# A causal depthwise convolution on TensorE: column tiles of 128x32 in float32 instead of a division over four engines

## The chip, the cores and the metric

The kernel runs as one program on the 8 cores of one Trainium2 chip (two dies of four). The metric is the device time of the slowest core in microseconds. The cores don't talk to each other; each has its own slice of the sequence and all the weights.

## What is computed

One inference step of a two-layer encoder. Layer 0 has a convolution module and a SwiGLU FFN, layer 1 sliding-window attention and a SwiGLU FFN. The change touches the convolution of layer 0 alone:

```python
def conv_tail(g_ext, w_dw, b_dw, ln_g, ln_b, w_pw2, b_pw2):
    c = lax.conv_general_dilated(
        g_ext, w_dw[:, None, :].astype(g_ext.dtype), window_strides=(1,), padding='VALID',
        dimension_numbers=('NWC', 'WIO', 'NWC'), feature_group_count=D_MODEL) + b_dw
    c = jax.nn.silu(layer_norm(c, ln_g, ln_b))
    return c @ w_pw2 + b_pw2
```

`g_ext` is the gated output of the first pointwise product, 30 earlier frames and then the sequence; there are 1024 channels and 31 taps, so c[t] is the sum over k of w_dw[k] * g_ext[t + k], channel by channel. All data are float32, and the prompt has 1024 frames (128 for each core, and a halo of 128 + 30), the sample 32.

## The kernel before

Channels lie on the 128 partitions in KD = 8 tiles, frames on the free axis: NE = 286 with the halo of the convolution, NT = 256 behind it. A weight tile is 128x1024 float32 (512 KB). SP loads it into one of 5 `raw` buffers (`load`, L605), ScalarE rounds it to fp32r (`whi`, `hi`, L630), VectorE makes the rest (`wlo`, `low`, L878), and TensorE multiplies high and low parts in three products (`proj`, L322). Each tile is prepared five places ahead of its use (AHEAD = 5), and a `raw` buffer is loaded anew when `low` has read it.

The stage around the change is one loop over the channel tiles c = 0 to 7, written out in the same way on each engine, with semaphores between. TensorE computes the gate projection g of c, the projection a of c, and then the taps of tile c - 1 (`taps`, L453); the results go round four PSUM banks. VectorE multiplies g by the norm factor `rs` (L892), ScalarE takes the sigmoid (L697), GpSimd masks it (L1218), VectorE makes `gx` out of a and the sigmoid (L949), and GpSimd adds the carried state to 30 columns (L1224, semaphore `gx_whole`). From there on tile c can be convolved.

The 31 taps are divided. ScalarE multiplies the first 10 (`products`, L683), which GpSimd adds up in `accp` (L1213). VectorE does 12 in two PSUM accumulators (`conv`, L916 and L920). TensorE does 9 (12 in the last tile; ScalarE and GpSimd have 3 there) as float32 matmuls with a diagonal 128x128 matrix for each tap, which ScalarE makes out of the identity (`diagonals`, L692; matmul L461). VectorE's `merge` (L930, L933, L935) adds the three parts and the bias into `cc`. It comes two tiles later in VectorE's order.

After the loop TensorE multiplies `cc` of all tiles by a matrix of 1/1024 for the mean of the LayerNorm (L479, two passes for each tile), VectorE subtracts it (L960), ScalarE squares, TensorE sums the squares (L486), ScalarE makes the inverse root (L734, L736), and the second pointwise product (`p2`) follows. The small matmuls of L451 (`spin`) compute nothing that is used.

In layer 1 the scores of attention (L506 to L508 and L515 to L517) use 64 rows of the array: a head's 64 dimensions lie on the lower or the upper half of the partitions. The loop over the halves s is the outer one.

Of the kernel before, what the change touches and what calls it, by code (L numbers as in the profile page):

```python
# [11 lines left out]
P = 128  # L12
D = 1024
# [38 lines left out]
C_DW = 82  # L52
C_MASK = C_DW + KD * TAPS
# [32 lines left out]
NPOOL, NPE = 10, 9  # L86
NDVE = TAPS - NPOOL - NPE

NPOOL_LAST, NPE_LAST = 3, 12

def by_pool(c):
    return NPOOL if c < KD - 1 else NPOOL_LAST

def by_pe(c):
    return NPE if c < KD - 1 else NPE_LAST
# [29 lines left out]
def build(nc):  # L127
# [4 lines left out]
    w_d = dram("w_d", [NW, P, D])  # L132
    small_d = dram("small_d", [P, NSMALL])
# [11 lines left out]
    with ExitStack() as ctx:  # L145
# [44 lines left out]
        with ExitStack() as c:  # L190
            sg = [sb(f"sg{i}", [P, NE], F32, c) for i in range(2)]
            ta = sb("ta", [P, NE], F32, c)
            prod = [sb(f"prod{i}", [P, NT], F32, c) for i in range(4)]
            accp = [sb(f"accp{i}", [P, NT], F32, c) for i in range(2)]

            ylf = prod
            diag = sb("diag", [P, NPE_LAST, P], F32, c)
# [10 lines left out]
        sb("s_room", [P, 8 * (2 * P + 1) + 16 * P])  # L208
# [42 lines left out]
        x_part, y_part, q_sum, xn_ready, diag_ready = (sem(n) for n in ("x_part", "y_part", "q_sum", "xn_ready", "diag_ready"))  # L251
        sig_ready, sig_masked, gx_ready, gx_whole = (sem(n) for n in ("sig_ready", "sig_masked", "gx_ready", "gx_whole"))
        prod_ready, padd, tap_done, c_part, c_sum = (sem(n) for n in ("prod_ready", "padd", "tap_done", "c_part", "c_sum"))
# [57 lines left out]
        def _(pe):  # L311
# [292 lines left out]
        def _(sp):  # L604
# [10 lines left out]
            for n in range(1, NW):  # L615
# [5 lines left out]
                load(n)  # L621
            for d in range(KD):
# [6 lines left out]
        def _(act):  # L629
# [40 lines left out]
            def products(c, t0, t1):  # L670
                for t in range(t0, t1):
                    if t == 0:
                        act.wait_ge(gx_whole, c + 1)
                        if c >= 2:

                            act.wait_ge(c_part, c - 1)
                        dst = accp[c % 2]
                    else:
                        r = c * (NPOOL - 1) + t - 1
                        if r >= 4:  # L680
                            act.wait_ge(padd, r - 3)
                        dst = prod[r % 4]
                    nc.scalar.activation(dst[:], gx[:, c, t:t + NT], ACT.Copy, scale=col(C_DW + TAPS * c + t)  # L683
                                         ).then_inc(prod_ready, 1)

            def diagonals(c, i0, i1):
                if c and i0 == 0:

                    full(act, ("cv", c - 1))
                n = by_pe(c)  # L690
                for i in range(i0, i1):
                    nc.scalar.activation(diag[:, i, :], ident[:], ACT.Copy, scale=col(C_DW + TAPS * (c + 1) - n + i)  # L692
                                         ).then_inc(diag_ready, 1)

            for c in range(KD):
# [6 lines left out]
                if c < KD - 1:  # L702
                    if c:
                        products(c - 1, NPOOL // 2, NPOOL)
                    diagonals(c, 0, NPE)
                else:

                    i1 = NPE_LAST // 3
                    diagonals(c, 0, i1)
                    for t in range(NPOOL // 2, NPOOL):  # L710
                        products(c - 1, t, t + 1)
                        i0, i1 = i1, min(i1 + 2, NPE_LAST)
                        diagonals(c, i0, i1)
                    diagonals(c, i1, NPE_LAST)
# [6 lines left out]
            products(KD - 1, 0, by_pool(KD - 1))  # L721

# [154 lines left out]
        def _(dve):  # L877
# [27 lines left out]
            taps = [0]  # L905

            def conv(c, q0, q1):

                X = [ps[:, 4 + 2 * (c % 2) + z, 0:NT] for z in range(2)]
                for q in range(q0, min(q1, TAPS - by_pe(c) - by_pool(c))):  # L910
                    t = by_pool(c) + q
                    src, w = gx[:, c, t:t + NT], col(C_DW + TAPS * c + t)
                    if q == 0:
                        dve.wait_ge(gx_whole, c + 1)
                    if q < 2:
                        ins = nc.vector.tensor_scalar(X[q], src, w, None, ALU.mult)  # L916
                    else:

                        dve.wait_ge(tap_done, taps[0] - 1)
                        ins = nc.vector.scalar_tensor_tensor(X[q % 2], src, w, X[q % 2], ALU.mult, ALU.add)  # L920
                    ins.then_inc(tap_done, 1)
                    taps[0] += 1

            def merge(c):

                X = [ps[:, 4 + 2 * (c % 2) + z, 0:NT] for z in range(2)]
                dve.wait_ge(padd, c * (NPOOL - 1) + by_pool(c) - 1)
                full(dve, ("cv", c))
                dve.wait_ge(tap_done, sum(TAPS - by_pe(i) - by_pool(i) for i in range(c + 1)))
                nc.vector.scalar_tensor_tensor(cc[:, c, :], X[0], col(C_BDW + c), accp[c % 2][:], ALU.add, ALU.add  # L930
                                               ).then_inc(c_part, 1)
                dve.wait_ge(c_part, c + 1)
                nc.vector.tensor_tensor(cc[:, c, :], X[1], cc[:, c, :], ALU.add).then_inc(c_sum, 1)  # L933
                dve.wait_ge(c_sum, c + 1)
                nc.vector.tensor_tensor(cc[:, c, :], ps[:, bank(("cv", c)), 0:NT], cc[:, c, :], ALU.add  # L935
                                        ).then_inc(free(("cv", c)), 1)

            for c in range(KD):
# [3 lines left out]
                if c < KD - 1:  # L942
                    low(N_AT["g", c] + AHEAD)
                if c:
                    conv(c - 1, 0, NDVE // 3)
# [7 lines left out]
                if c:  # L953
                    conv(c - 1, NDVE // 3, TAPS)
# [381 lines left out]
```

## Time and profile before

| | us |
|---|---|
| median of 3 runs | 565.66 (565.11 to 584.41) |
| the profiled execution | 569.23 |
| its span, slowest core (3) | 567.4 |
| spans of the 8 cores | 558.7 to 567.4 |

| engine | busy us | share of the span |
|---|---|---|
| TensorE, matmuls | 536.4 | 95% |
| TensorE, weight loads | 522.2 | 92% |
| VectorE | 429.3 | 76% |
| ScalarE | 345.4 | 61% |
| GpSimd | 79.9 | 14% |

The profile names engines PE (matmuls), PEld (weight loads), DVE (VectorE), ACT (ScalarE), POOL (GpSimd) and SP. Times are microseconds from the span's start, durations of single instructions nanoseconds. L12 is line 12 of the kernel. The end of a matmul is modelled, and matmuls are pipelined, so a record lasts longer than the step from one start to the next. A float32 matmul shows as two records with a weight load each (two passes). "128*128 128x256" is the rows and columns of the array and the moving operand. In square brackets stands idle time ahead of an instruction, and what ended it. The convolution stage lies between about 20 and 112 us.

### The profile page before, as it was taken

The numbers are of one execution on the slowest core, as the hardware profiler recorded it, in microseconds if no ns is written. First come the engines' busy times: TensorE is split into PE (matmuls) and PEld (weight loads), VectorE is DVE, ScalarE is ACT, GpSimd is POOL, SyncE is SP. The second block draws the span as 40 slices with busy tenths as digits, with TensorE's granted clock in tenths as the row PEclk, the third lists the DMA queues.
The fourth block names the chain that finished last, engine by engine and source line by source line (L and its number), as shares of the span: only waits on it lengthen the run. The fifth ranks groups of instructions, "written<-read, shape, count | busy, mean of one in ns | idle before, by whom it ended". The sixth has DMA issues, their size and how long they took to land.

```text
span 567.4 us, 10464 instructions; the slowest of 8 cores (558.7 to 567.4 us)
## 1 busy us (share of the span) xinstructions
PE 536.4 (95%) x4082; PEld 522.2 (92%) x4082; DVE 429.3 (76%) x774; ACT 345.4 (61%) x627; POOL 79.9 (14%) x103
## 2 busy tenths in 40 slices
PE   2999998889999999999999999988899999999998
PEld 1999987679899999999999999967899999999997
DVE  3789989987877676767555556996878999998663
ACT  5888788686654444444544446884457676667550
POOL 2167877401200000000001110000020000000000
PEclk9999999899999999999999999997999999999999
DMA  8843232622787666666555677500482888778770
GB/s 219 284 125 113 80 106 76 60 88 76 217 222 192 185 187 186 187 186 183 186 183 164 188 238 246 160 3 0 153 293 84 266 287 265 255 256 257 252 225 18
DMA packets 30769, 98.63 MB, mean 174 GB/s; under 512 B 5488, under 2 KB 7280, under 8 KB 30592
## 3 DMA queue, kind: packets, MB, share of 16 engines
q1 hardware_dynamic: 29152, 94.36, 54.6%
q10 hardware_dynamic: 1568, 3.59, 2.9%
q8 instruction: 33, 0.54, 0.4%
q14 instruction: 16, 0.13, 0.1%
HBM read 96.71 MB, written 1.43 MB: 173 GB/s over the span
## 4 chain that ended last, share of the span: by engine, by line
PE 75%; DVE 8%; ACT 7%; POOL 5%; issue 4%; DMA 2%; SPq 0%; POOLq 0%; DVEq 0%
PE ps L320 69%; POOL accp L1213 5%; ACT diag L692 2%; PE ps L451 2%; DMA x<-x_d 2%; DVE ps L920 2%; ACT prod L683 1%; DVE sco L1120 1%; DVE wlo L882 1%; PE ps L400 1%; ACT whi L636 1%; DVE ptl L1135 1%; PE ps L530 1%; ACT sg L697 1%; ACT accp L683 1%
## 5 line engine op out<-in xcount | busy, mean ns | idle before, releaser
L882 DVE TENSOR_TENSOR wlo<-raw,whi 128x1024 fp32r<-128x1024 f32 x176 | 219.0, 1248 | 70.2 <-ACT whi L636 69.7
L320 PE MATMUL ps<-xhl,whi 128*128 128x256 f32 (+3 forms) x1440 | 251.4, 307 | 13.0 <-ACT whi L636 10.3
L636 ACT ACTIVATE whi<-raw 128x1024 fp32r<-128x1024 f32 x176 | 185.1, 1055 | 124.8 <-PE ps L320 120.4
L320 PEld LDWEIGHTS ps<-xhl,whi 128*128 128x128 f32 x1440 | 210.4, 190 | 16.4 <-issue 10.5
L320 PE MATMUL ps<-xhl,wlo 128*128 128x160 f32 (+3 forms) x928 | 173.4, 266 | 0.0
L320 PEld LDWEIGHTS ps<-xhl,wlo 128*128 128x128 f32 x928 | 147.5, 192 | 0.0
L320 PE MATMUL ps<-hid,whi 128*128 128x256 f32 (+1 forms) x528 | 108.1, 303 | 0.0
L320 PE MATMUL ps<-hid,wlo 128*128 128x256 f32 (+1 forms) x352 | 91.7, 260 | 0.0
L320 PEld LDWEIGHTS ps<-hid,whi 128*128 128x128 f32 x528 | 87.1, 189 | 0.0
L320 PEld LDWEIGHTS ps<-hid,wlo 128*128 128x128 f32 x352 | 66.8, 190 | 0.0
L1213 POOL TENSOR_TENSOR accp<-accp,prod 128x256 f32<-128x256 f32 x65 | 50.8, 781 | 16.7 <-ACT prod L683 10.0
L1201 POOL TENSOR_TENSOR ssum<-sq 128x572 f32<-128x572 f32 (+3 forms) x4 | 6.0, 1508 | 273.0 <-ACT sq L778 156.5
L461 PE MATMUL ps<-gx,diag 128*128 128x256 f32 x150 | 35.4, 391 | 5.5 <-POOL gx L1224 4.1
L461 PEld LDWEIGHTS ps<-gx,diag 128*128 128x128 f32 x150 | 28.8, 196 | 10.4 <-issue 6.4
L683 ACT ACTIVATE prod<-gx,small 128x256 f32<-128x256 f32 x65 | 29.6, 498 | 11.5 <-POOL accp L1213 11.5
L920 DVE SCALAR_TENSOR_TENSOR ps<-gx,small,ps 128x256 f32<-128x256 f32 x84 | 34.2, 480 | 0.0
L892 DVE TENSOR_TENSOR t<-ps,rs 128x256 f32<-128x256 f32 x44 | 18.7, 424 | 11.1 <-PE ps L320 8.5
L692 ACT ACTIVATE diag<-ident,small 128x128 f32<-128x128 f32 x75 | 23.1, 387 | 0.0
L1026 DVE TENSOR_REDUCE t<-ps 128x160 f32<-128x320 f32 x44 | 21.3, 484 | 0.6 <-PE ps L320 0.6
L765 ACT ACTIVATE hid<-af 128x256 fp32r<-128x256 f32 (+1 forms) x44 | 16.3, 370 | 8.3 <-DVE af L1013 7.8
L1013 DVE TENSOR_TENSOR af<-sl,t 128x256 f32<-128x256 f32 (+1 forms) x44 | 16.5, 376 | 4.9 <-DVE t L1026 0.5
L451 PE MATMUL ps<-ident 128*128 128x128 f32 x118 | 16.2, 296 | 2.8 <-DVE mn L1120 2.8
(147 smaller groups left out, 529.1 us busy)
## 6 DMA issues: line engine op xcount, KB each, us to landing
raw<-w_d SPq DMA_DIRECT2D x176, 512.0 KB, 4.5
bias<-bias_d ACTq DMA_DIRECT2D x1, 2048.0 KB, 10.0
x<-x_d SPq DMA_DIRECT2D x4, 286.0 KB, 8.7
y_d<-x SPq DMA_DIRECT2D x8, 80.0 KB, 2.3
small<-small_d ACTq DMA_DIRECT2D x1, 374.0 KB, 6.5
sbias<-sbias_d ACTq DMA_DIRECT2D x1, 320.0 KB, 10.2
conv_d<-gx SPq DMA_DIRECT2D x2, 120.0 KB, 12.0
k_d<-kraw ACTq DMA_DIRECT2D x1, 160.0 KB, 2.3
```

The source lines that it names most:

```text
L320: return nc.tensor.matmul(o, w[:, wc], src, start=start, stop=stop)
L451: nc.tensor.matmul(ps[:, 4, 0:P], ident[:], ident[:], start=True, stop=True)
L461: ins = nc.tensor.matmul(ps[:, b, 0:NT], diag[:, i, :], gx[:, c, t:t + NT], start=(i == 0), stop=(i == n - 1))
L636: nc.scalar.activation(whi[wslot(n)][:], raw[n % RAW][:], ACT.Copy).then_inc(w_hi, 1)
L683: nc.scalar.activation(dst[:], gx[:, c, t:t + NT], ACT.Copy, scale=col(C_DW + TAPS * c + t)).then_inc(prod_ready, 1)
L692: nc.scalar.activation(diag[:, i, :], ident[:], ACT.Copy, scale=col(C_DW + TAPS * (c + 1) - n + i)).then_inc(diag_ready, 1)
L882: nc.vector.tensor_tensor(wlo[wslot(n)][:], raw[n % RAW][:], f(whi[wslot(n)][:]), ALU.subtract).then_inc(w_lo, 1)
L892: nc.vector.tensor_tensor(dst, ps[:, bank(key), 0:n], rs[:, c0:c0 + n], ALU.mult).then_inc(free(key), 1)
L920: ins = nc.vector.scalar_tensor_tensor(X[q % 2], src, w, X[q % 2], ALU.mult, ALU.add)
L1013: nc.vector.tensor_tensor(af[ft % 2][:, 0:n], sl[ft % 2][:, 0:n], t2[ft % 2][:, 0:n], ALU.mult).then_inc(a_ready, 1)
L1026: nc.vector.tensor_reduce(dst, both, mybir.AxisListType.X, ALU.add).then_inc(free(key), 1)
L1213: nc.gpsimd.tensor_tensor(accp[c % 2][:], accp[c % 2][:], prod[r % 4][:], ALU.add).then_inc(padd, 1)
```

## The change

All 31 taps go to TensorE. The array is used as four column tiles of 128 rows and 32 columns (Q = 32). Column tile g makes the 32 channels g of the channel tile, in PSUM partitions 32g to 32g + 31. Its 128 rows hold four copies of the signal of these 32 channels, copy z shifted by z frames (`xs`, SHIFTS = 4). A 128x32 weight then applies four taps at once, and TURNS = 8 of them, each 4 frames further on, cover the 31 taps (the last one has 96 rows). The weights are laid out on the host (`dw_d`, 512 KB for each channel tile) and loaded by SP into two buffers.

The 16 copies of a tile, each from 32 partitions to 32 others, are made by VectorE (10, `spread`) and ScalarE (6, `shifted`). `merge` is one addition of the bias. ScalarE's products and diagonals, GpSimd's additions and VectorE's taps are gone, and `small` gets smaller by 248 columns. In VectorE's order `low` of the last two tiles of the loop now stands in it instead of behind the LayerNorm's sums, and for the last tile the copies come ahead of the second of them.

```diff
             def taps(c):
 
                 b = take(("cv", c))
-                pe.wait_ge(gx_whole, c + 1)
-                n = by_pe(c)
-                for i in range(n):
-                    t = TAPS - n + i
-                    pe.wait_ge(diag_ready, NPE * c + i + 1)
-                    ins = nc.tensor.matmul(ps[:, b, 0:NT], diag[:, i, :], gx[:, c, t:t + NT], start=(i == 0), stop=(i == n - 1))
+                pe.wait_ge(dw_in[c % 2], 16 * (c // 2 + 1))
+                pe.wait_ge(xs_dve, len(BY_DVE) * (c + 1))
+                pe.wait_ge(xs_act, len(BY_ACT) * (c + 1))
+                for u in range(TURNS):
+                    r = slice(0, Q * left(u))
+                    for g in range(QUADS):
+                        ins = nc.tensor.matmul(ps[Q * g:Q * (g + 1), b, 0:NT], dw[c % 2][r, g, u, :],
+                                               xs[c % 2][r, g, SHIFTS * u:SHIFTS * u + NT], start=(u == 0), stop=(u == TURNS - 1))
                 ins.then_inc(t_full, 1)
...
+        def shifted(c, g, z):
+
+            n = NT + SHIFTS * max(u for u in range(TURNS) if left(u) > z)
+            return xs[c % 2][Q * z:Q * (z + 1), g, 0:n], gx[Q * g:Q * (g + 1), c, z:z + n]
...
                 load(n)
+                if n in (2, 4):
+                    k = n // 2 - 1
+                    sp.dma_start(dw[k][:].rearrange("p g u m -> p (g u m)"), dw_d[k]).then_inc(dw_in[k], 16)
+                c = (n - 2 * AHEAD - 1) // 2
+                if n == 2 * c + 2 * AHEAD + 1 and 2 <= c < KD:
+                    full(sp, ("cv", c - 2))
+                    sp.dma_start(dw[c % 2][:].rearrange("p g u m -> p (g u m)"), dw_d[c]).then_inc(dw_in[c % 2], 16)
...
                 hi(N_AT["g", c] + AHEAD)
-                if c:
-                    products(c - 1, 0, NPOOL // 2)
                 hi(N_AT["a", c] + AHEAD)
...
+                if c >= 2:
+                    full(act, ("cv", c - 2))
+                act.wait_ge(gx_whole, c + 1)
+                for g, z in BY_ACT:
+                    dst, src = shifted(c, g, z)
+                    nc.scalar.activation(dst, src, ACT.Copy).then_inc(xs_act, 1)
...
+            def spread(c):
+
+                if c >= 2:
+                    full(dve, ("cv", c - 2))
+                dve.wait_ge(gx_whole, c + 1)
+                for g, z in BY_DVE:
+                    dst, src = shifted(c, g, z)
+                    nc.vector.tensor_copy(dst, src).then_inc(xs_dve, 1)
...
+                nc.vector.tensor_scalar(cc[:, c, :], ps[:, bank(("cv", c)), 0:NT], col(C_BDW + c), None, ALU.add
                                         ).then_inc(free(("cv", c)), 1)
...
+                if c == KD - 1:
+                    spread(c)
+                low(N_AT["a", c] + AHEAD)
                 if c < KD - 1:
-                    low(N_AT["a", c] + AHEAD)
-                if c:
-                    conv(c - 1, NDVE // 3, TAPS)
-            conv(KD - 1, 0, TAPS)
+                    spread(c)
```

VectorE's order for tile c = 2, from the sigmoid's input to the end of its turn. Before:

```order
L892 TENSOR_TENSOR sg<-ps,rs 128x286
L930 SCALAR_TENSOR_TENSOR cc<-ps,small,accp 128x256
L933 TENSOR_TENSOR cc<-ps,cc 128x256
L935 TENSOR_TENSOR cc<-ps,cc 128x256
L882 TENSOR_TENSOR wlo<-raw,whi 128x1024
L916 TENSOR_SCALAR ps<-gx,small 128x256 x2
L920 SCALAR_TENSOR_TENSOR ps<-gx,small,ps 128x256 x2
L892 TENSOR_TENSOR ta<-ps,rs 128x286
L949 SCALAR_TENSOR_TENSOR gx<-ta,small,sg 128x286
L882 TENSOR_TENSOR wlo<-raw,whi 128x1024
L920 SCALAR_TENSOR_TENSOR ps<-gx,small,ps 128x256 x8
```

And now, in the same place:

```order
L871 TENSOR_TENSOR sg<-ps,rs 128x286
L896 TENSOR_SCALAR cc<-ps,small 128x256
L861 TENSOR_TENSOR wlo<-raw,whi 128x1024
L871 TENSOR_TENSOR ta<-ps,rs 128x286
L909 SCALAR_TENSOR_TENSOR gx<-ta,small,sg 128x286
L861 TENSOR_TENSOR wlo<-raw,whi 128x1024
L891 COPY xs<-gx 32x284 x3
L891 COPY xs<-gx 32x280
L891 COPY xs<-gx 32x284 x3
L891 COPY xs<-gx 32x280
L891 COPY xs<-gx 32x284 x2
```

The taps on tile c - 1, which stood on both sides of the second projection, are replaced by ten copies of tile c itself, behind the second split.

The start of SP's queue now (raw tiles, and dw for the taps); before, the 23 loads of raw tiles stood there without a break:

```order
L617 DMA raw<-w_d 128x1024
L622 DMA x<-x_d 128x572 x3
L617 DMA raw<-w_d 128x1024 x2
L632 DMA dw<-dw_d 128x1024
L617 DMA raw<-w_d 128x1024 x2
L632 DMA dw<-dw_d 128x1024
L617 DMA raw<-w_d 128x1024 x11
L636 DMA dw<-dw_d 128x1024
```

The first two dw loads have moved in between raw tiles 2 and 3 and between 4 and 5; the others follow after every second raw tile from 15 on.

## Rows read from the trace of the kernel before

**Rows 1.** The page: engine, busy us, share of the span, instructions.

```profile
PE 536.4 (95%) x4082; PEld 522.2 (92%) x4082; DVE 429.3 (76%) x774; ACT 345.4 (61%) x627; POOL 79.9 (14%) x103
```

**Rows 2.** Windows, first and last of six: busy, clock, DMA share, GB/s.

```profile
30.02:40.20 10.18, 10.18 (x69) 9.70 (x68) 9.22 (x18) 8.43 (x22) 8.31 (x11) 1.00 0.54 146
...
82.10:93.30 11.20, 10.58 (x66) 9.66 (x67) 10.22 (x21) 9.26 (x23) 8.74 (x11) 1.00 0.33 96
```

**Rows 3.** Timeline of PE: start us, us, line, operation, operands, records.

```profile
30.02 4.05 PE L461 MATMUL ps<-gx,diag 128*128 128x256 f32 x18
...
37.05 2.25 PE L320 MATMUL ps<-xhl,whi 128*128 128x286 f32 x16
...
40.18 4.05 PE L461 MATMUL ps<-gx,diag 128*128 128x256 f32 x18
```

**Rows 4.** Chain that ended last, one block: start us, us, engine, tile, line.

```profile
69.16 0.74 POOL accp L1213
...
69.93 0.51 ACT prod L683
70.44 2.22 ACT diag L692 x8
```

**Rows 5.** Timeline, all engines, end of the convolution stage.

```profile
98.73 0.45 DVE L892 TENSOR_TENSOR ta<-ps,rs 128x286 f32<-128x286 f32 x1
...
101.21 0.24 POOL L1224 TENSOR_TENSOR gx<-gx,small 128x30 f32<-128x30 f32 x1
...
101.55 6.80 PE L461 MATMUL ps<-gx,diag 128*128 128x256 f32 x24 [4.11 <-POOL gx L1224]
...
108.19 3.19 PE L479 MATMUL ps<-cc,ones_d 128*128 128x256 f32 x14
...
111.87 0.70 PE L479 MATMUL ps<-cc,ones_d 128*128 128x256 f32 x2 [0.50 <-DVE cc L935]
...
116.61 2.35 DVE L882 TENSOR_TENSOR wlo<-raw,whi 128x1024 fp32r<-128x1024 f32 x2
```

**Rows 6.** Timeline of PE in attention's scores: larger unit, then the small one.

```profile
361.09 0.24 PE L320 MATMUL ps<-xhl,wlo 128*128 128x160 f32 x1
361.26 0.38 PE L506 MATMUL ps<-kh,qh 64*128 64x256 f32 x1
...
361.61 0.38 PE L506 MATMUL ps<-kh,qh 64*128 64x256 f32 x2
...
373.22 0.28 PE L516 MATMUL ps<-skl,qsh 64*128 64x160 f32 x2
373.32 0.28 PE L517 MATMUL ps<-skh,qsl 64*128 64x160 f32 x2
```

**Rows 7.** Line 534, weight loads: ns min/median/max, first and last start, forms.

```profile
L534 PEld LDWEIGHTS ps<-ident,sco x8: 97/120/142, 382.2 to 398.6; 128*128 128x128 f32 x4, 128*32 128x32 f32 x4
```

**Rows 8.** Groups from 28.8 to 96: busy us, mean ns, idle before.

```profile
L882 DVE TENSOR_TENSOR wlo<-raw,whi 128x1024 fp32r<-128x1024 f32 x12 | 17.8, 1487 | 1.6 <-ACT whi L636 1.6
...
L949 DVE SCALAR_TENSOR_TENSOR gx<-ta,small,sg 128x286 f32<-128x286 f32 x6 | 3.9, 642 | 0.6
```

**Rows 9.** Timeline, all engines, start of the kernel.

```profile
7.32 0.17 DVE L896 TENSOR_SCALAR nsink<-small 128x20 f32<-128x20 f32 x1
...
16.24 1.06 ACT L636 ACTIVATE whi<-raw 128x1024 fp32r<-128x1024 f32 x1 [0.64 <-DMA raw<-w_d]
...
17.70 1.06 ACT L636 ACTIVATE whi<-raw 128x1024 fp32r<-128x1024 f32 x1 [0.40 <-DMA raw<-w_d]
...
20.82 0.50 ACT L655 ACTIVATE rs<-ps,eps 128x286 f32<-128x286 f32 x1 [0.64 <-PE ps L404]
...
26.32 0.52 DVE L949 SCALAR_TENSOR_TENSOR gx<-ta,small,sg 128x286 f32<-128x286 f32 x1
26.76 1.22 DVE L882 TENSOR_TENSOR wlo<-raw,whi 128x1024 fp32r<-128x1024 f32 x1
```

**Rows 10.** Line 1224, all its instructions: ns min/median/max, first and last start.

```profile
L1224 POOL TENSOR_TENSOR gx<-gx,small x8: 243/1217/1226, 26.9 to 101.2; 128x30 f32<-128x30 f32 x8
```

More of the change, by code:

```diff
@@ L82, with left @@
 AHEAD = SPLIT
[L86 to L97, printed above, removed]
+Q = 32
+QUADS = 4
+SHIFTS = 4
+TURNS = (TAPS + SHIFTS - 1) // SHIFTS
+NX = SHIFTS * (TURNS - 1) + NT
+def left(turn):
+    return min(SHIFTS, TAPS - SHIFTS * turn)
+BY_DVE = [(g, z) for g in range(QUADS) for z in range(SHIFTS)][:10]
+BY_ACT = [(g, z) for g in range(QUADS) for z in range(SHIFTS)][10:]
 UNITS = [("own", 0), ("own", 1), ("smp", 0), ("own", 2), ("own", 3), ("smp", 1)]
@@ L180, in build @@
             cc = sb("cc", [P, KD, NT], F32, c)
+            dw = [sb(f"dw{i}", [P, QUADS, TURNS, Q], F32, c) for i in range(2)]
         with ExitStack() as c:
@@ L192, in build @@
             ta = sb("ta", [P, NE], F32, c)
[L193 to L197, printed above, removed]
+            ylf = [sb(f"ylf{i}", [P, NT], F32, c) for i in range(4)]
+            xs = [sb(f"xs{i}", [P, QUADS, NX], F32, c) for i in range(2)]
         with ExitStack() as c:
@@ L250, in build @@
             "xh_ready", "xl_ready", "sq_ready", "ss_ready", "rs_ready"))
-        x_part, y_part, q_sum, xn_ready, diag_ready = (sem(n) for n in ("x_part", "y_part", "q_sum", "xn_ready", "diag_ready"))
+        x_part, y_part, q_sum, xn_ready = (sem(n) for n in ("x_part", "y_part", "q_sum", "xn_ready"))
+        xs_dve, xs_act, dw_in = sem("xs_dve"), sem("xs_act"), [sem(f"dw_in{i}") for i in range(2)]
         sig_ready, sig_masked, gx_ready, gx_whole = (sem(n) for n in ("sig_ready", "sig_masked", "gx_ready", "gx_whole"))
-        prod_ready, padd, tap_done, c_part, c_sum = (sem(n) for n in ("prod_ready", "padd", "tap_done", "c_part", "c_sum"))
         c_mid, c_sq, c_pair, lnr_ready, z_ready, y_tmp, yh_ready, yl_ready = (sem(n) for n in (
@@ L668, in _ @@
             nc.scalar.preload_act_table_set("sigmoid_and_others")
[L670 to L693, printed above, removed]
             for c in range(KD):
@@ L698, in _ @@
                 hi(N_AT["g", c] + AHEAD)
-                if c:
-                    products(c - 1, 0, NPOOL // 2)
                 hi(N_AT["a", c] + AHEAD)
-                if c < KD - 1:
-                    if c:
[L704 to L714, printed above, removed]
+                if c >= 2:
[4 more added lines that the diff above has]
+                    nc.scalar.activation(dst, src, ACT.Copy).then_inc(xs_act, 1)
             act.dma_start(sbias[:], sbias_d).then_inc(bias_in, 16)
@@ L941, in _ @@
                     merge(c - 2)
-                if c < KD - 1:
-                    low(N_AT["g", c] + AHEAD)
+                low(N_AT["g", c] + AHEAD)
                 if c:
-                    conv(c - 1, 0, NDVE // 3)
+                    dve.wait_ge(gx_ready, c)
                 times_rs(ta[:], ("a", c), NE)
@@ L965, in _ @@
                 nc.vector.tensor_tensor(sqf[:, 2 * j, 0:NT], sqf[:, 2 * j, 0:NT], sqf[:, 2 * j + 1, 0:NT], ALU.add).then_inc(c_pair, 1)
-            low(N_AT["g", KD - 1] + AHEAD)
-            low(N_AT["a", KD - 1] + AHEAD)
             dve.wait_ge(lnr_ready, 1)
@@ L1205, in _ @@
             pool.wait_ge(small_in, 16)
-            def adds(c, t0, t1):
-                for t in range(t0, t1):
-                    r = c * (NPOOL - 1) + t - 1
-                    pool.wait_ge(prod_ready, c * NPOOL + t + 1)
-                    if t > 1:
-                        pool.wait_ge(padd, r)
-                    nc.gpsimd.tensor_tensor(accp[c % 2][:], accp[c % 2][:], prod[r % 4][:], ALU.add).then_inc(padd, 1)
             for c in range(KD):
@@ L1219, in _ @@
                                         ).then_inc(sig_masked, 1)
-                if c:
-                    adds(c - 1, 1, NPOOL // 2)
                 pool.wait_ge(gx_ready, c + 1)
@@ L1225, in _ @@
                                         small[:, C_ST + PAD * c:C_ST + PAD * (c + 1)], ALU.add).then_inc(gx_whole, 1)
-                if c:
-                    adds(c - 1, NPOOL // 2, NPOOL)
-            adds(KD - 1, 1, by_pool(KD - 1))
             for e in range(1, 4):
@@ L1317 @@
         small = np.concatenate(par + [mask, state.reshape(P, KD * PAD), sinks, ssinks], axis=1)
-        m = {"x_d": xe, "w_d": tiles, "small_d": small, "bias_d": bias, "sbias_d": sbias, "ck_d": ck, "cv_d": cv}
+        m = {"x_d": xe, "w_d": tiles, "dw_d": dw, "small_d": small, "bias_d": bias, "sbias_d": sbias, "ck_d": ck, "cv_d": cv}
         maps.append({n: np.ascontiguousarray(v, dtype=f32) for n, v in m.items()})
```

40 lines of the change are left out of this document (9 added, 31 removed).

## The prediction

> **What bounds the kernel now.** I read the page first, then the windows by block, the timeline of TensorE, the chain, and last the end of the stage. The page says that TensorE is busy 95% of the span [rows 1]; a share of busy time does not tell which engine sets the pace of one stage. The windows do: a block is one channel tile, two projections and the taps of the tile before, and the first of six blocks takes 10.18 us, the last 11.20 [rows 2]. TensorE's work in a block is 48 projection matmuls (24 of them from 37.05 to 40.18, 0.1305 each) = 6.26 us, and 9 taps that the trace shows as 18 passes in 4.05 us. The last pass's record is 0.38, so 17 steps take 3.67, 0.215 each; 18 of them 3.87. Together 10.1 us [rows 3]. So the first blocks run at TensorE's pace and the last ones at another, which the chain of waits gives to GpSimd's adds and ScalarE's products and diagonals [rows 4]. At the end the kernel waits for VectorE alone: the last projection is scaled at 98.73, gx is whole at 101.45, TensorE's last passes run up to 108.2 or so, 14 passes of the LayerNorm mean follow, and VectorE's taps and sums hold its last pair back to 111.87 [rows 5]. This last pair is my yardstick, since the code behind it is unchanged but for two splits of weights.
>
> The profiled execution has a span of 567.4 us and took 569.23; the median of the runs is 565.66. I work out a difference on the profiled one and take it off the median. About 2% (11.3 us) is what a measurement of this kernel can tell from no change.
>
> **TensorE's new taps.** Removed per block: 18 passes over 128 columns of the array. Added: 32 matmuls, 64 passes of the same 256 float32 elements, each over 32 of its columns. One after another they take 64 x 0.215 = 13.8 us; four side by side, 16 x 0.215 = 3.44 us. Which of them holds decides everything, and no column tiles that follow each other stand in this trace. The nearest rows are attention's scores, which use 64 of the array's 128 rows. There matmuls of the two row halves lie side by side: in the small unit two at 373.22 and two at 373.32, though in the program all three of one half stand ahead of the three of the other. In the larger unit (six and six) the second half joins at 361.61, with the fourth matmul, when three of the first half still wait [rows 6]. Column tiles in this program order need just that: while four passes run, three in between wait for their own tile. Two loads with their matmuls in 0.10 us are 0.050 a pair, and 64 pairs in 3.44 us need 0.054. A load of 32 columns is shorter than one of 128 (97 against 142 ns) [rows 7], so the loads don't forbid it. From whole-array matmuls to half arrays a step of 0.17 us is seen (361.09 to 361.26) where steps of 0.10 are usual; I allow 0.1 at each such change, two a block. With 0.26 for a pace a little under the ideal: 3.44 + 0.2 + 0.26 = 3.9 us, against 3.87 now. The ends are 3.45 and 13.8. I take the low side because the nearest rows show tiles of different places overlap in full.
>
> The Trainium skill's page "TensorE: Matmul & The Clock Gate", section "Part 3: Packing small matmuls — row/col tiling", has three column tiles at 2.38 times the speed of one. Four at that efficiency would be about 4.3 us a tile by an estimate from that page, and the sum below would end 2.8 us later.
>
> **The copies.** VectorE loses 12 taps a block, its three-step merge becomes one step, and it gets 10 copies of 32 partitions x 284 elements. No such copy is in the trace. Nearest rows: gx has two inputs and takes 0.64 [rows 8]; a product of 286 elements out of PSUM takes 0.45 [rows 5]; the small one of 20 elements takes 0.17 [rows 9]. A copy has one input and no PSUM side; I take 0.33, with 0.2 and 0.64 as ends: 3.3 us for ten (2.0 to 6.4). VectorE's block is then 0.45 + 0.42 (merge) + 2 x 1.49 + 0.45 + 0.64 + 3.3 = 8.2 us, under TensorE's 10.2: hidden, save in the first and the last tile. ScalarE loses 10 products and 9 diagonals and gets 6 copies, each at most a product's 0.51 [rows 4]: 3.1 us beside VectorE's 3.3. GpSimd keeps a mask and a sum of up to 1.23 us [rows 10], so the pace of 11.2 us goes.
>
> **The start.** Two new loads of 512 KB stand in SP's queue ahead of raw tiles 3 and 5. ScalarE waits there for raw tiles (0.64, then 0.40 us) and gets one every 1.46 us [rows 9]. Tiles 3 and 4 come that much later; the wait of 0.64 ahead of the first Ln takes up part, so rs is 0.8 us late. gx of tile 0 then ends at 26.84 + 0.8 = 27.64, the split behind it at 28.9, the ten copies at 32.2. TensorE starts its first taps at 30.02 now [rows 3] and will at 32.3: a cost of 2.3 us. The later dw loads wait for taps that are done by then, and find the DMA engines busy for a share of 0.33 to 0.54 [rows 2]. I cost them at nothing: each is asked for about a block ahead of its taps.
>
> **The sum.** First taps 32.3; six blocks of 6.26 + 3.9 = 61.0: the last projection ends at 93.3. Then 0.45 + 0.52 for gx, 0.7 for GpSimd's sum (0.24 to 1.23) [rows 5, 10], 3.3 of copies and 0.3 of gaps = 5.3: the last taps start at 98.6, behind those of tile 6 (3.9 us), which end at 97.2. Taps 3.9: 102.5. Then 14 passes of the mean, which ran while VectorE was still adding and now stand behind the taps: 3.0 us. Last pair at 105.5, against 111.87. With T for the taps of a tile, last pair = 78.2 + 7T. Gain 6.4 us, less some 0.2 for a start that meets GpSimd's sum: 6.2. The two splits that leave the tail (2.35 us from 116.61) [rows 5] lie beside ScalarE's Ln and Exp, so they bring nothing, and all behind stays.
> 565.66 - 6.2 = 559.5 us, a span of the slowest core near 561. With T from 3.5 to 4.6 this is 556.7 to 564.4.
>
> **The rivals.**
> 1. More gain: T = 3.45, copies at 0.2, no late start (first taps at 30.1): 30.1 + 58.3 + 4.0 + 3.45 + 3.0 = 98.9, 13.0 us gained, 552.7. The overlap of rows 6 is complete, which speaks for it; against it, every term must be at its low end.
> 2. Slower, by one mechanism: TensorE starts passes strictly in the order of the program, or feeds loads and matmuls no faster than its single stream does. In order, only the second pass of one tile lies beside the first of the next: 32 x 0.215 + 0.2 = 7.1 us; last pair 127.9, 16 later, 581.7. At the projections' 0.1305 a pair, 64 take 8.4: 591. It costs from T = 4.8 on and is slower than 2% from T = 6.4. For it: no single stream in these rows goes under 0.13 a pair. Against: two halves do, and out of order [rows 6].
> 3. Column tiles never lie side by side: T = 13.8, last pair near 175, 629 us. Rows 6 speak against it, but those are row tiles, which read different partitions; column tiles all read the same 128.
> The same page and section of the Trainium skill says that a weight load overlaps running matmuls only when their rows of the array differ, and column tiles share all rows. By that rule loads and matmuls would go in turn, rival 3 or worse. The trace disagrees for the whole array: steps of 0.215 us leave no room for a load of the same 128 rows, and each pass has one [rows 3].
> 4. The copies take 0.64 us: VectorE's block is 11.3 us and sets the pace. The copies of tile 0 end at 35.3, of tile 7 at 35.3 + 79.1 - 1.5 = 112.9, last pair 119.8: 573.6. For it: source and target lie in different partitions, which no row shows.
>
> **How the numbers follow.** Forecast 0.62, rival 1 0.08, rival 4 or a T of 4.6 to 6 0.08, rival 2 0.15, rival 3 0.07. So faster by over 2% 0.08, within 2% 0.70, slower 0.22. The range from 553 to 583 holds the forecast, rival 4, and about half of rivals 1 and 2, some 8 in 10. The forecast's own range is 556 to 565.
>
> **What would show it.** Right: the 64 passes of a tile within 3.5 to 4.6 us, all blocks near 10.2 us, the first taps near 32.3 with VectorE's copies as what they waited for, the last pair of the mean near 105.5, GpSimd gone from the chain. Wrong: a tap stretch of 7 or 14 us, taps that wait for copies in the middle blocks, copies over 0.5 us, ScalarE waiting for raw tiles in the middle, or a lower granted clock between the tap stretches.

## The result, and the profile after

| | before | after |
|---|---|---|
| median of 4 runs, us | 565.77 (565.11 to 584.41) | 582.66 (580.88 to 583.64) |
| the profiled execution | 569.23 | 583.05 |
| its span, slowest core | 567.4 | 581.1 |
| last pair of the LayerNorm mean, slowest core | 111.87 | 128.32 |

The ratio after to before is 1.0278 (95% interval 1.0243 to 1.0312). By the two medians the changed kernel is 16.9 us slower, where the prediction had it 6.2 us faster. All cores show it: their last pairs of the mean start between 126.34 and 128.32. In some executions, such as those at 584.41 here and at 578.06 in experiment 3 and all of experiment 6, part of the cores ran at a lower granted clock and took longer, for a reason that no run here settles, so no reading below rests on these cores or, in experiment 6, on the median and the ratio.

The page of the changed kernel, the busy row, the granted clock in 40 slices, the chain's row by engine and three rows of the transfers:

```profile
PE 533.7 (92%) x4444; PEld 510.0 (88%) x4444; DVE 405.1 (70%) x738; ACT 314.3 (54%) x527; POOL 29.7 (5%) x38
...
PEclk9989999579999999999999999998999999999999
...
PE 83%; DVE 6%; DMA 6%; ACT 2%; issue 1%; SPq 1%; POOL 0%; DVEq 0%
...
raw<-w_d SPq DMA_DIRECT2D x176, 512.0 KB, 4.6
dw<-dw_d SPq DMA_DIRECT2D x8, 512.0 KB, 7.1
...
conv_d<-gx SPq DMA_DIRECT2D x2, 120.0 KB, 14.6
```

Against [rows 1] TensorE is busy for 2.7 us less, and GpSimd for 50 us less. So work did leave, and yet the kernel is slower: TensorE's idle time grew from 31.0 to 47.4 us of the span. The clock has its lowest digit, 5, in slice 8 (102 to 116 us), and a 7 behind it. DMA stands in the chain with 6%, half of it the load of dw. The start and the blocks first, in the timeline of TensorE (start, us, line, operands, records; in brackets the idle time and what ended it):

```profile
31.23 5.35 PE L468 MATMUL ps<-xs,dw 128*32 128x256 f32 x64 [2.23 <-DVE xs L891]
36.51 2.36 PE L326 MATMUL ps<-xhl,whi 128*128 128x286 f32 x16
...
42.98 3.66 PE L468 MATMUL ps<-xs,dw 128*32 128x256 f32 x64
46.57 2.36 PE L326 MATMUL ps<-xhl,whi 128*128 128x286 f32 x16
```

Column tiles do lie side by side. From 42.98 to 46.57 are 3.59 us for 64 passes, 16 x 0.215 = 3.44 and a little more, and a block lasts 10.06 us (36.51 to 46.57). Between 36.51 and 42.98 lie 6.47 us for the 48 projection matmuls, 0.21 above their 6.26; with 3.59 that makes an effective T of 3.80. What VectorE and ScalarE do for it (groups: busy us, mean ns | idle before):

```profile
L695 ACT ACTIVATE xs<-gx 32x284 f32<-32x284 f32 (+1 forms) x48 | 20.9, 436 | 13.8 <-POOL gx L1172 12.8
L891 DVE COPY xs<-gx 32x284 f32<-32x284 f32 x80 | 23.9, 299 | 3.9 <-POOL gx L1172 1.4
```

Ten copies take 3.27 us in the first tile (27.70 to 30.97) and 3.26 in the last, a step of 0.33 each. Up to here the sizes are near those of the forecast. Then the end of the stage, where [rows 5] stood before. First the timeline of all engines:

```profile
93.48 3.66 PE L468 MATMUL ps<-xs,dw 128*32 128x256 f32 x64
...
95.15 3.26 DVE L891 COPY xs<-gx 32x284 f32<-32x284 f32 x10 [0.42 <-POOL gx L1172]
...
119.31 5.95 PE L468 MATMUL ps<-xs,dw 128*32 128x256 f32 x64 [22.17 <-DMA dw<-dw_d]
...
125.19 3.72 PE L487 MATMUL ps<-cc,ones_d 128*128 128x256 f32 x16
```

and SP's queue in the same stretch:

```profile
86.10 0.43 SPq L636 DMA_DIRECT2D dw<-dw_d  x1
95.07 0.62 SPq L627 DMA_DIRECT2D conv_d<-gx  x1
...
96.43 3.59 SPq L617 DMA_DIRECT2D raw<-w_d  x2
100.07 0.78 SPq L636 DMA_DIRECT2D dw<-dw_d  x1
```

The last row is the mean; the last two of its 16 records start at 128.32. The copies of the last tile end at 98.41, and the taps start at 119.31: TensorE waits 22.17 us for the weights of its last taps. The program asks for them behind raw tiles 24 and 25, and those stand behind the two stores of the convolution's state, which wait for the whole of gx. Tile 25 needs a buffer that VectorE's split at 98.44 must free first, and in this tile the split stands behind the copies. The chain of waits has the same steps:

```profile
98.44 1.24 DVE wlo L861
99.69 0.33 SPq L617
...
100.07 19.15 DMA dw<-dw_d
```

So the request comes 1.7 us after the copies end, and the transfer then takes 19.15 us where the median of all dw loads is 7.1. The transfers issued between 92 and 130 us (KB each, median us to landing) show in what company:

```profile
raw<-w_d SPq DMA_DIRECT2D x2, 512.0 KB, 17.3
dw<-dw_d SPq DMA_DIRECT2D x1, 512.0 KB, 19.2
sbias<-sbias_d ACTq DMA_DIRECT2D x1, 320.0 KB, 12.8
conv_d<-gx SPq DMA_DIRECT2D x2, 120.0 KB, 14.6
```

The two stores write 30 columns of 4 bytes for each channel, in pieces of 120 bytes. The kernel before issued them too, at 101.48, but SP's next load stood at 117.85, after the mean, so TensorE waited for nothing that they held up in SP's queue. The same view of the kernel before has the same slow pair:

```profile
conv_d<-gx SPq DMA_DIRECT2D x2, 120.0 KB, 12.0
```

The wait is paid for once more. Windows (us, then busy time and instructions of PE, PEld, DVE, ACT and POOL, granted clock, DMA share, GB/s):

```profile
30.00:36.50 6.50, 5.27 (x64) 3.30 (x64) 4.61 (x9) 2.88 (x5) 1.61 (x2) 0.74 0.34 99
43.00:46.60 3.60, 3.60 (x66) 1.99 (x65) 3.24 (x7) 1.96 (x4) 1.24 (x1) 1.00 0.49 157
...
102.00:119.30 17.30, 0.00 (x0) 0.02 (x1) 0.00 (x0) 0.00 (x0) 0.00 (x0) 0.50 0.82 124
119.30:126.00 6.70, 6.69 (x68) 3.76 (x69) 0.48 (x1) 0.00 (x0) 0.00 (x0) 0.65 0.01 2
```

While TensorE waits its granted clock falls to 0.50, that is 1.2 of 2.4 GHz, and the last taps take 5.95 us instead of 3.66.

### The profile page after: what moved, and what is told of

Same layout as the page of the kernel before. It is cut to its first block, busy times and chain, and to the rows that moved or that the text cites. A ratio compares the mean times of both kernels' runs of the same rounds, so it can differ in the third digit from the quotient of the medians.

```text
span 581.1 us, 10951 instructions; the slowest of 8 cores (571.3 to 581.1 us)
## 1 busy us (share of the span) xinstructions
PE 533.7 (92%) x4444; PEld 510.0 (88%) x4444; DVE 405.1 (70%) x738; ACT 314.3 (54%) x527; POOL 29.7 (5%) x38
## 4 chain that ended last, share of the span: by engine, by line
PE 83%; DVE 6%; DMA 6%; ACT 2%; issue 1%; SPq 1%; POOL 0%; DVEq 0%
PE ps L326 73%; PE ps L468 5%; DMA dw<-dw_d 3%; DMA raw<-w_d 2%; PE ps L457 2%; DVE wlo L861 1%; DVE xs L891 1%; DVE sco L1078 1%; PE ps L487 1%; DVE ptl L1093 1%; ACT whi L651 1%; DVE cc L920 0%; PE ps L584 0%; DVE sco L1088 0%; SPq L617 0%
## 5 line engine op out<-in xcount | busy, mean ns | idle before, releaser
L861 DVE TENSOR_TENSOR wlo<-raw,whi 128x1024 fp32r<-128x1024 f32 x176 | 215.9, 1230 | 79.5 <-ACT whi L651 78.7
L468 PE MATMUL ps<-xs,dw 128*32 128x256 f32 (+1 forms) x512 | 33.3, 418 | 24.5 <-DMA dw<-dw_d 22.2
L468 PEld LDWEIGHTS ps<-xs,dw 128*32 128x32 f32 (+1 forms) x512 | 18.6, 120 | 37.0 <-issue 29.4
L695 ACT ACTIVATE xs<-gx 32x284 f32<-32x284 f32 (+1 forms) x48 | 20.9, 436 | 13.8 <-POOL gx L1172 12.8
L891 DVE COPY xs<-gx 32x284 f32<-32x284 f32 x80 | 23.9, 299 | 3.9 <-POOL gx L1172 1.4
L871 DVE TENSOR_TENSOR t<-ps,rs 128x256 f32<-128x256 f32 x44 | 18.7, 424 | 11.4 <-PE ps L326 9.0
L896 DVE TENSOR_SCALAR cc<-ps,small 128x256 f32<-128x256 f32 x8 | 3.8, 476 | 25.3 <-PE ps L468 25.3
L711 ACT ACTIVATE sq<-cc 128x256 f32<-128x256 f32 x8 | 2.7, 417 | 29.1 <-DVE cc L920 29.1
L738 ACT ACTIVATE sl<-t 128x256 f32<-128x256 f32 (+1 forms) x44 | 16.0, 364 | 4.2 <-DVE t L984 3.8
## 6 DMA issues: line engine op xcount, KB each, us to landing
sbias<-sbias_d ACTq DMA_DIRECT2D x1, 320.0 KB, 12.8
```

The costliest lines, as they stand in the source:

```text
L468: ins = nc.tensor.matmul(ps[Q * g:Q * (g + 1), b, 0:NT], dw[c % 2][r, g, u, :], xs[c % 2][r, g, SHIFTS * u:SHIFTS * u + NT], start=(u == 0 ...
L695: nc.scalar.activation(dst, src, ACT.Copy).then_inc(xs_act, 1)
L738: nc.scalar.activation(sl[ft % 2][:, 0:n], t1[ft % 2][:, 0:n], ACT.Silu).then_inc(sl_ready, 1)
L861: nc.vector.tensor_tensor(wlo[wslot(n)][:], raw[n % RAW][:], f(whi[wslot(n)][:]), ALU.subtract).then_inc(w_lo, 1)
L871: nc.vector.tensor_tensor(dst, ps[:, bank(key), 0:n], rs[:, c0:c0 + n], ALU.mult).then_inc(free(key), 1)
L891: nc.vector.tensor_copy(dst, src).then_inc(xs_dve, 1)
```

## The experiments

The theory: the one late, slow load of dw accounts for the whole loss, and without it the prediction's sum holds. Rivals: the loss has another share in the blocks or the LayerNorm; the load is slow whatever stands ahead of it; it was merely asked for too late. The first four experiments ran on one chip (the kernel before: 567.61, 11 runs), the last four on another (566.49, 7 runs). The ratios are to the kernel before on the same chip.

### 1. The last dw load ahead of the stores

```diff
                 if TAGS[n] == ("G", 0, 0):
+                    full(sp, ("cv", KD - 3))
+                    sp.dma_start(dw[1][:].rearrange("p g u m -> p (g u m)"), dw_d[KD - 1]).then_inc(dw_in[1], 16)
                     sp.wait_ge(gx_whole, KD)
...
-                if n == 2 * c + 2 * AHEAD + 1 and 2 <= c < KD:
+                if n == 2 * c + 2 * AHEAD + 1 and 2 <= c < KD - 1:
```

> The changed kernel with one line moved: the load of dw for channel tile 7 is asked for ahead of the two small stores of gx (conv_d) and the two raw tiles behind them. Theory: the whole loss is TensorE's 22.2 us wait for this load; the column tiles themselves run four side by side. Then the last taps start when the copies end (about 98.5), the last pair of the LayerNorm mean near 105, and the time is 582.7 - 23 = 559 to 560 us, ratio to the kernel before about 0.99. Rival: the added dw traffic or the column tiles slow something else too; then the wait for dw goes but the time stays above 566.

Measured: 559.93 us (559.6 to 561.62), ratio 0.9867 (0.9813 to 0.9921). TensorE at the end, slowest core:

```profile
93.74 3.66 PE L468 MATMUL ps<-xs,dw 128*32 128x256 f32 x64
98.94 3.66 PE L468 MATMUL ps<-xs,dw 128*32 128x256 f32 x64 [1.53 <-DVE xs L893]
```

One transfer moved takes 22.7 us off the changed kernel's median, and the last taps now wait for the copies, as forecast. The last pair stands at 102.8 to 105.65 on the eight cores. So the loss was, to within the measurement, all in that wait and the clock behind it.

### 2. The stores behind the last dw load

```diff
-                if TAGS[n] == ("G", 0, 0):
-                    sp.wait_ge(gx_whole, KD)
-                    sp.dma_start(conv_d[:, :, 0, :], gx[:, :, S0 + TS:S0 + TS + PAD]).then_inc(out_done, 16)
-                    sp.dma_start(conv_d[:, :, 1, :], gx[:, :, NE - PAD:NE]).then_inc(out_done, 16)
...
                     sp.dma_start(dw[c % 2][:].rearrange("p g u m -> p (g u m)"), dw_d[c]).then_inc(dw_in[c % 2], 16)
+                    if c == KD - 1:
+                        sp.wait_ge(gx_whole, KD)
+                        sp.dma_start(conv_d[:, :, 0, :], gx[:, :, S0 + TS:S0 + TS + PAD]).then_inc(out_done, 16)
+                        sp.dma_start(conv_d[:, :, 1, :], gx[:, :, NE - PAD:NE]).then_inc(out_done, 16)
```

> The changed kernel with the two stores of gx moved behind the load of dw for tile 7, which keeps its own place (behind raw tile 25, so it is asked for near 99.7 as now). It tells the late request from the packets ahead of it. Theory: both count, the packets most: the load lands in 5 to 7 us and not in 19, the last taps start near 105 to 107, 12 to 15 us earlier than in the changed kernel: 568 to 571 us. Rival (the late request alone is to blame, and the load needs its 19 us whatever stands ahead): no change, 582 us.

Measured: 572.27 us (570.85 to 574.7), ratio 1.0085 (1.0055 to 1.0115). SP's queue, TensorE, and the transfers from 92 to 130 us:

```profile
94.68 6.31 SPq L617 DMA_DIRECT2D raw<-w_d  x2
101.03 1.25 SPq L631 DMA_DIRECT2D dw<-dw_d  x1
```

```profile
109.58 5.94 PE L468 MATMUL ps<-xs,dw 128*32 128x256 f32 x64 [11.48 <-DMA dw<-dw_d]
```

```profile
raw<-w_d SPq DMA_DIRECT2D x2, 512.0 KB, 4.6
dw<-dw_d SPq DMA_DIRECT2D x1, 512.0 KB, 8.5
sbias<-sbias_d ACTq DMA_DIRECT2D x1, 320.0 KB, 3.9
```

The request is no earlier (101.03), but it lands in 8.5 us instead of 19.15, and the raw tiles in 4.6 instead of 17.3. The wait of 22.17 us thus has three parts: 10.7 us from the stores ahead (the means of the eight cores, 21.5 and 10.8, give the same), 1.5 us for the copies, which is due anyway (experiment 1), and the other 10 or so because the load is asked for only when the copies are done. Of the expectation's two causes both count, but the stores make up half and not most: the load took 8.5 us and not 5 to 7, and the time of 572.27 lies above the 568 to 571 forecast. The rival, no change at all, falls. All eight cores agree: dw lands in 5.6 to 9.5 us instead of 16.8 to 20.3. The load on ScalarE's queue lands sooner too, in 3.3 to 4.5 us instead of 5.8 to 12.8: the stores slow the transfers of both queues, not just those behind them in SP's.

### 3. Start and end moved, with experiment 1's load

Three things more: the first two dw loads both behind raw tile 4, the copies of tile 0 ahead of the second split, and half of the mean's passes between the taps of tiles 6 and 7.

```diff
-                if n in (2, 4):
-                    k = n // 2 - 1
-                    sp.dma_start(dw[k][:].rearrange("p g u m -> p (g u m)"), dw_d[k]).then_inc(dw_in[k], 16)
+                if n == 4:
+                    for k in range(2):
+                        sp.dma_start(dw[k][:].rearrange("p g u m -> p (g u m)"), dw_d[k]).then_inc(dw_in[k], 16)
...
-            taps(KD - 1)
...
+            taps(KD - 1, lambda: (take(("lmean",)), mean_of(0, 4)))
+            ins = mean_of(4, KD)
...
-                if c == KD - 1:
+                if c in (0, KD - 1):
                     spread(c)
```

> As dw7_before_conv_out, and three more moves: dw of tiles 0 and 1 are asked for behind raw tile 4; the copies of tile 0 stand ahead of the second split, as those of tile 7 do; and the first 8 of the 16 passes of the LayerNorm mean run between the taps of tile 6 and of tile 7, in TensorE's wait for the last copies. Theory: TensorE sets the pace of the whole stage, so about 1.5 us at the start and 1.2 us at the end come off dw7_before_conv_out: 556 to 557 us. Rival: VectorE's order sets the pace in the middle, and the early start is lost by tile 3: 558 to 559 us.

Measured: 558.91 us (557.69 to 578.06), ratio 0.9844 (0.9787 to 0.9901), 1.0 us under experiment 1, within the noise of both. The 556 to 557 us of the theory were missed. The rival's number, 558 to 559, was met, but not by its mechanism, VectorE's order. TensorE shows why so little came of it (chain of waits, slowest core), and the transfers between 44 and 53 us with it:

```profile
43.97 6.47 PE ps L326 x48
50.43 1.27 issue
51.71 3.66 PE ps L470 x64
```

```profile
dw<-dw_d SPq DMA_DIRECT2D x1, 512.0 KB, 5.9
```

The start gained about a microsecond (first taps at 29.9 on the mean of the eight cores, 31.1 in experiment 1), and the third tile gave it back (51.7 in both): its dw load is issued at 45.68 and lands 5.9 us later, at 51.6, when the taps could have started at 50.4. The row names no cause ("issue"); that it is this load is read from the times, and in experiment 7, which asks for it earlier, the wait is gone. So the third tile's load is asked for too late as well, and a late start had hidden it. In the changed kernel it shows already on the four cores with the quicker first taps: the taps of tile 2 come 10.8 to 11.2 us behind those of tile 1 there, not 10.06.

### 4. One column tile after the other

The question is whether the fourfold overlap comes from the array alone or from the order of the program as well. With experiment 1's load, the two loops change places:

```diff
-                for u in range(TURNS):
-                    r = slice(0, Q * left(u))
-                    for g in range(QUADS):
+                for g in range(QUADS):
+                    for u in range(TURNS):
+                        r = slice(0, Q * left(u))
```

> As dw7_before_conv_out, with the two loops of the taps exchanged: all 8 turns of column tile 0 stand first, then those of tile 1, 2 and 3. The same 64 passes, only their order differs. If TensorE keeps a queue for each column tile that reaches far ahead, a channel tile still takes about 3.5 us. If it looks only a few matmuls ahead (attention's larger unit let a matmul start past three that wait), tiles overlap only where one ends and the next begins: 12 to 13.8 us for each channel tile, 8 x 9 to 10 us more in all, near 635 us.

Measured: 619.21 us, one run: slower by far, as forecast, but by some 16 us less than the 635. Core 2:

```profile
31.79 11.48 PE L468 MATMUL ps<-xs,dw 128*32 128x256 f32 x64 [1.87 <-DVE xs L893]
43.20 2.36 PE L326 MATMUL ps<-xhl,whi 128*128 128x286 f32 x16
...
49.67 11.50 PE L468 MATMUL ps<-xs,dw 128*32 128x256 f32 x64
```

The same 64 passes take 11.4 us instead of 3.59, a little under the 12 to 13.8 forecast. One by one they would take 64 x 0.215 = 13.8, so each of the three changes of column tile saves some 0.8 us, three or four passes. Read as a mechanism (argued from this number, not shown by a row): a matmul can pass a few that wait for their own tile, not the 15 that wait here. The prediction had leaned on rows 6 for just this, three that wait, and the order of the program keeps it to three.

### 5. All dw loads one block earlier

Two numbers change, nothing else:

```diff
-                c = (n - 2 * AHEAD - 1) // 2
-                if n == 2 * c + 2 * AHEAD + 1 and 2 <= c < KD:
+                c = (n - 2 * AHEAD + 1) // 2
+                if n == 2 * c + 2 * AHEAD - 1 and 2 <= c < KD:
```

> The changed kernel with two numbers changed: dw of tile c is asked for behind raw tile 2c + 9 instead of 2c + 11. So dw of tile 7 stands ahead of the two stores of gx, and dw of tile 2, which TensorE still waits for on some cores (taps of tile 2 start 11.4 us behind those of tile 1 instead of 10.1), comes a block earlier. Theory: the load order is the whole loss; last pair of the mean between 102.5 and 105 on all cores, taps 10.1 us apart throughout, time 559 to 560 us, ratio 0.985. Rival: the order of the loads matters through the raw tiles behind them, which come later now: ScalarE's waits for raw tiles grow and the time stays at 561 to 563.

Measured: 559.13 us (558.07 to 560.1), ratio 0.9883 (0.9846 to 0.992), as the theory had it; the last pair of the mean stands at 102.8 to 104.8. SP's queue and TensorE:

```profile
85.96 0.33 SPq L636 DMA_DIRECT2D dw<-dw_d  x1
93.89 0.63 SPq L627 DMA_DIRECT2D conv_d<-gx  x1
```

```profile
97.48 3.66 PE L468 MATMUL ps<-xs,dw 128*32 128x256 f32 x64 [1.53 <-DVE xs L891]
```

The last dw load is now the one at 85.96, ahead of the stores. This is experiment 1's result by the plainest edit: two numbers in the schedule of one queue were worth 23 us. It moves the loads of tiles 2 to 6 as well, so it alone would not single out the last one; experiment 1 does.

### 6. All sixteen copies on VectorE

On top of experiment 5, to learn how near VectorE is to setting the pace:

```diff
-BY_DVE = [(g, z) for g in range(QUADS) for z in range(SHIFTS)][:10]
-BY_ACT = [(g, z) for g in range(QUADS) for z in range(SHIFTS)][10:]
+BY_DVE = [(g, z) for g in range(QUADS) for z in range(SHIFTS)][:16]
+BY_ACT = [(g, z) for g in range(QUADS) for z in range(SHIFTS)][16:]
...
-                pe.wait_ge(xs_act, len(BY_ACT) * (c + 1))
```

> As dw_one_block_ahead, with all 16 copies of a tile made by VectorE and none by ScalarE. VectorE's block becomes 0.46 + 0.48 + 2 x 1.23 + 0.46 + 0.52 + 16 x 0.33 = 9.7 us with the gaps, against TensorE's 10.07. Theory (TensorE sets the pace, VectorE is hidden but for the first and the last tile): 2.0 us later at the start and 2.0 at the end, 563 to 564 us. Rival (VectorE bounds the block, as my fourth rival had it): blocks of 10.6 us or more, 567 us and above.

Measured: 591.53 us (589.11 to 635.55), ratio 1.0443 (1.0403 to 1.0482). I read core 0 (granted clock 0.985), whose span is 570.0 against 553.7 in experiment 5:

```profile
76.25 3.66 PE L467 MATMUL ps<-xs,dw 128*32 128x256 f32 x64 [0.79 <-DVE xs L890]
...
78.22 1.23 DVE L860 TENSOR_TENSOR wlo<-raw,whi 128x1024 fp32r<-128x1024 f32 x1 [1.24 <-ACT whi L650]
...
81.76 5.26 DVE L890 COPY xs<-gx 32x284 f32<-32x284 f32 x16 [0.20 <-POOL gx L1171]
...
87.17 1.71 PE L467 MATMUL ps<-xs,dw 128*32 128x256 f32 x27 [0.79 <-DVE xs L890]
```

The theory's 563 to 564 us, some 4 more than experiment 5, are missed. On this core the first blocks still take 10.06 to 10.27 us; from 65.33 on they take 10.92, and TensorE waits for copies in each. So the rival is right for the later blocks: they wait for VectorE. But VectorE isn't full: it is busy for 8.88 us of a block. It waits 1.24 us for ScalarE's rounding, which stands behind a sigmoid that needs VectorE's product. That loop of two engines and a sum on GpSimd is 10.92 us long (from the product at 76.13 to the next at 87.05), and the copies are part of it. The 2 us that six more copies add would have fitted by busy time, and they don't by the chain.

The blocks are only 2.8 of the 13.5 us by which this core's mean of the LayerNorm starts later than in experiment 5 (113.81 against 100.33). The first taps start 1.5 us later and the last ones wait 6.33 us for copies instead of 1.53, and behind these longer waits both run slower, 5.95 and 5.79 us instead of 3.66.

### 7. The loads a block earlier, with start and mean moved

Experiment 5 with experiment 3's moves, dw 0 and 1 behind raw tiles 4 and 5 (the copies of tile 0 and the mean as there):

```diff
-                if n in (2, 4):
-                    k = n // 2 - 1
+                if n in (4, 5):
+                    k = n - 4
```

> As dw_one_block_ahead, with dw of tiles 0 and 1 asked for behind raw tiles 4 and 5, the copies of tile 0 ahead of the second split, and half of the mean's passes between the taps of tiles 6 and 7. In mean_and_start_moved TensorE waited 1.3 us for dw of tile 2; that goes. Theory: 1.5 us at the start and 1.2 at the end off dw_one_block_ahead: 556 to 557.5 us. Rival: the wait moves to a raw tile, and it stays at 558.9.

Measured: 555.46 us (554.48 to 555.81), ratio 0.9816 (0.9783 to 0.9848), a little better than the 556 to 557.5 forecast: 11 us under the kernel before on the same chip and 27 under the changed one. Slowest core:

```profile
29.86 3.66 PE L470 MATMUL ps<-xs,dw 128*32 128x256 f32 x64 [0.53 <-DVE xs L895]
...
90.22 3.66 PE L470 MATMUL ps<-xs,dw 128*32 128x256 f32 x64
93.81 1.99 PE L487 MATMUL ps<-cc,ones_d 128*128 128x256 f32 x8
95.74 3.66 PE L470 MATMUL ps<-xs,dw 128*32 128x256 f32 x64
```

From 29.86 to 90.22 are six blocks of 10.06. The idle time ahead of the last taps (1.53 us in experiment 5) is filled with eight passes of the mean, and the last pair comes at 98.78 to 100.93.

### 8. TensorE kept busy ahead of the first taps

Experiment 7, with small matmuls that nobody uses in the gap before the first taps, in case the clock of those taps still costs something:

```diff
                 proj(("a", c), 0, NE, xh, xl)
+                if c == 1:
+                    spin(7)
                 if c:
                     taps(c - 1)
```

> As start_and_mean_moved, with 7 matmuls that compute nothing (the kernel's own warm-up passes) ahead of the taps of tile 0, where TensorE waits for VectorE's copies. In the changed kernel the taps of tile 0 took 4.5 to 5.0 us instead of 3.3 on the cores where TensorE had idled over 2 us and the granted clock had fallen. Theory: those cores gain 1.5 us, the others nothing: 556 us, the same within the measurement. Rival: the copies come early enough in this version, the passes delay the taps by up to 1 us.

Measured: 557.0 us (555.83 to 558.36), ratio 0.9846 (0.981 to 0.9883).

```profile
29.01 1.72 PE L457 MATMUL ps<-ident 128*128 128x128 f32 x14
30.66 3.66 PE L470 MATMUL ps<-xs,dw 128*32 128x256 f32 x64
```

No gain, 1.5 us more if anything, as the rival had it: on the mean of the eight cores the first taps start at 30.3 instead of 29.3. With a gap of 0.5 to 0.6 us the first taps take 3.66 already on every core of experiment 7, so there was nothing left to gain from the clock. The expectation's numbers for the changed kernel were off: its first taps took 4.93 to 5.35 us on four cores and 3.66 on the others, and TensorE had idled for over 2 us on all eight.

## Why the prediction was wrong

- **The step that failed** is in the paragraph on the start: "The later dw loads wait for taps that are done by then, and find the DMA engines busy for a share of 0.33 to 0.54 [rows 2]. I cost them at nothing: each is asked for about a block ahead of its taps." For tiles 2 to 6 that holds only roughly (86.10 for taps at 93.48, 7.4 us), and four cores wait up to 1.1 us in the third tile. For tile 7 it is false: what was costed is the wait in front of the load itself, not what stands ahead of it in SP's queue. There stood two stores that wait for the last gx and slow what follows them, and a raw tile that waits for a split behind the last copies. The term costed at 0 was 22.17 us of wait less the 1.53 for the copies that was due anyway, and 2.3 us of slower taps: 22.9, and moving the load alone gave 22.7 back (experiment 1).
- **No rival had this mechanism.** Rival 2 gives 581.7, close to the measured 582.66, but by taps of 7.1 us; they took 3.59. The price agrees by chance. The wide range of 553 to 583 holds the measured time at its very edge, but by none of the mechanisms that it was made for, which is luck too.
- **The blocks:** T = 3.9 was forecast, 3.80 measured, with 0.21 us for the two changes between whole and partial array as allowed (0.2). Rival 3 needs 13.8, and even with the order turned round the taps took 11.4 (experiment 4).
- **What was drawn from the page on TensorE:** by the rule of the Trainium skill's page "TensorE: Matmul & The Clock Gate", section "Part 3: Packing small matmuls — row/col tiling", that a weight load overlaps running matmuls only when their rows differ, loads and matmuls of column tiles would go in turn. The trace differs, and it decides: 64 loads of 0.110 us, 7.0 us one by one, and 64 passes lie in 3.59 us, and TensorE's matmuls are busy for all of the window from 43.00 to 46.60, in which 65 loads lie. The estimate of 4.3 us from the same section is too high: T was 3.80.
- **The copies:** 0.33 a step forecast, 0.33 measured; ten in 3.27 us. Rival 4's 0.64 falls. That VectorE stays hidden holds, but with less room than its 8.2 us of work say: with six copies more the loop through VectorE, ScalarE and GpSimd sets the pace of the later blocks, with VectorE busy for 8.88 of 10.92 us (experiment 6).
- **The start:** first taps forecast at 32.3, measured at 31.23 on the slowest core and at 30.9 to 32.5 on the eight. On the mean of the eight they go from 29.4 to 31.5, 2.1 us of the 2.3 named. What was not foreseen is the clock: these taps took 4.93 to 5.35 us on four cores and 3.66 on the other four.
- **The end:** last pair at 105.5 forecast; without the wait it is at 102.8 to 105.65. The time of 559.5 then comes out as 559.93 and 559.13, in kernels that are not the one that was asked about. That it is so close is in part luck: on the slowest core of experiment 1 a start 0.6 us earlier and six blocks 0.6 us shorter than in the sum make up for first taps that took 5.35 us, 1.7 more than the others.

The prediction's own list of what to look for named raw tiles as the only transfers that could be late. The new load's queue was looked at from its head (what the load itself waits for) and not for what stands between it and its user.

## What to carry to other kernels

A load added to a queue costs what its neighbours make of it: write down for each instance, the last one above all, when the item ahead of it can be issued, what that waits for, and when its user wants the data. A pattern "one for every second tile" that is right in the middle can be wrong in its last turn, where stores or the next stage come in between. Column tiles gave 3.8 times the speed of one here when the program took turns between them, and 1.2 times when it didn't (13.8 us worked out for one by one, against 3.59 and 11.4).

## What the runs showed of the hardware

- Two stores of 120 KB in pieces of 120 bytes, issued ahead of it, raised the landing time of a 512 KB load on the same queue from 8.5 to 19.15 us, of two more from 4.6 to 17.3, and of a 320 KB load on another queue from 3.9 to 12.8. On the eight cores these are 5.6 to 9.5 against 16.8 to 20.3, 4.0 to 4.8 against 15.8 to 17.7, and 3.3 to 4.5 against 5.8 to 12.8. No run varied the size of the pieces, so it is not shown that this size is the reason.
- Four 128x32 column tiles in float32 do 64 passes with 64 loads in 3.59 us when interleaved, and in 11.4 us one tile after another.
- TensorE's granted clock was 0.50 while it waited 22 us, and its taps ran 5.95 us instead of 3.66 behind it. At the start, gaps of 2.23 to 2.81 us were followed by taps of 4.93 to 5.35 us on four cores, and gaps of 2.49 to 3.31 us by taps of 3.66 on the other four, so the length of the gap did not decide it. Behind gaps of 0.5 to 0.6 us (experiment 7) all eight took 3.66.
- A copy of 32 partitions x 284 float32 elements to other partitions takes 0.30 us on VectorE and 0.44 on ScalarE.
